# Tile loads of 1 MB into pair slots, single-row sources spread by TensorE, and 22 tiles on the full array, in a decoder layer on 8 cores

## The diff under test

- The ring has 12 slots of two tiles (1 MB). The first 24 loads fill their halves with single tiles, with a semaphore for each half. From tile 18 on a load brings two tiles, one contiguous block [128, 2048] in memory, and waits until both tiles that its slot held are done; the last two tiles of the stream are single loads into one slot.
- Three pair slots lie over the mixer's x buffers (`more`, from tile 68 on) and six over the memory's buffers (`over_mem`), of which two join at tile 114 and four at tile 130, each with a wait on what frees it.
- The mask (4 KB) and the last gain and shift (8 KB) are loaded as single rows; TensorE spreads them over the partitions with a matmul against a row of ones, and ScalarE and VectorE copy them out of PSUM. Before, the transfers repeated the row for every partition (512.5 KB and 4 x 128 KB).
- 22 of the tiles 57 to 113 are applied as one matmul of 128 columns for a block instead of two of 64.
- 14 instead of 18 matmuls at the start; in the last mixer step the scan of channel block 6 stands ahead of the guard of block 7; the memset of z stands after the scores; x's last 512 KB come as two blocks of their own.

```diff
@@ -98,32 +98,46 @@
 
 
 
-SLOTS = 22
-MORE = 6
-JOIN = 72
-PARTS = 1
-PW = TW // PARTS
-LOADS = ([("x", 0), ("w", 0), ("x", 1), ("x", 2), ("x", 3)] + [("w", t) for t in range(1, 6)]
-         + [("g", 0)] + [("w", t) for t in range(6, 22)] + [("g", 1)] + [("w", t) for t in range(22, N_ALL)])
-
-
-X_PIECES = ((0, 2), (2, 4), (4, 6), (6, 7), (7, 8))
-X_STARTS = [k0 for k0, _ in X_PIECES]
+SLOTS = 12
+MORE = 3
+OVER_MEM = 6
+SINGLES = ([("x", 0), ("w", 0), ("x", 1), ("x", 2), ("x", 3)] + [("w", t) for t in range(1, 6)]
+           + [("g", 0)] + [("w", t) for t in range(6, 18)] + [("g", 1)])
+N_SINGLE = sum(kind == "w" for kind, _ in SINGLES)
+LAST_PAIR = N_ALL - 2
+LOADS = SINGLES + [("pair", t) for t in range(N_SINGLE, LAST_PAIR, 2)] + [("w", LAST_PAIR), ("w", LAST_PAIR + 1)]
+
+
+JOINS = {68: range(SLOTS, SLOTS + MORE), 114: (SLOTS + MORE, SLOTS + MORE + 1),
+         130: range(SLOTS + MORE + 2, SLOTS + MORE + OVER_MEM)}
+X_CHUNKS = 3
+X_STARTS = [0, 2, 4, 6, 7]
+X_ENDS = [2, 4, 6, 7, 8]
 X_OF_CHUNK = (1, 2, 3, 5)
 
 
 def slots():
 
-    order, held, found = list(range(SLOTS)), {}, []
-    for at in range(len(LOADS)):
-        if at == JOIN:
-            order = list(range(SLOTS, SLOTS + MORE)) + order
-        slot = order.pop(0)
-        order.append(slot)
-        before, count = held.get(slot, (None, 0))
-        count += LOADS[at][0] != "x"
-        found.append((slot, before, count))
-        held[slot] = (at, count)
+    assert len(SINGLES) == 2 * SLOTS
+    order, held, found, counts = [], {}, {}, {}
+    for at, (kind, t) in enumerate(SINGLES):
+        pair, half = divmod(at, 2)
+        counts[pair, half] = int(kind != "x")
+        found[kind, t] = (pair, half, (), counts[pair, half])
+        held[pair] = held.get(pair, ()) + ((kind, t),)
+    order = list(range(SLOTS))
+    for kind, t in LOADS[len(SINGLES):]:
+        if kind == "w" and t == LAST_PAIR + 1:
+            found[kind, t] = (pair, 1, (), 0)
+            counts[pair, 1] = counts.get((pair, 1), 0) + 1
+            found[kind, t] = (pair, 1, (), counts[pair, 1])
+            continue
+        order = list(JOINS.get(t, ())) + order
+        pair = order.pop(0)
+        order.append(pair)
+        counts[pair, 0] = counts.get((pair, 0), 0) + 1
+        found[kind, t] = (pair, 0, held.get(pair, (("new", pair),)), counts[pair, 0])
+        held[pair] = (("w", t), ("w", t + 1))
     return found
 
 
...
+FULL = {N_SCO + (8 * i + 4) // 3 for i in range(22)}
+
+def build(nc, xt, xh, memt, memn, stream, single, gates, params, rows, masks, out):
     with ExitStack() as ctx:
         def sb(name, shape, dt=F32):
...
@@ -239,20 +264,25 @@
             prod = t1("prod", [P, N68])
             cv = t1("cv", [P, N66])
         later = ctx.enter_context(ExitStack())
-        more = later.enter_context(nc.sbuf_tensor("more", [P, MORE, TW], F32))
+        more = later.enter_context(nc.sbuf_tensor("more", [P, MORE, 2 * TW], F32))
         dev_gain = later.enter_context(nc.sbuf_tensor("dev_gain", [P, KC, N66 + 2], F32))
         folded = later.enter_context(nc.sbuf_tensor("folded", [P, FOLD, 2], F32))
         with ExitStack() as region:
+            def t_mem(name, shape, dt=F32):
+                return region.enter_context(nc.sbuf_tensor(name, list(shape), dt))
+            mem_t = t_mem("mem_t", [P, KC, NM])
+            mem_n = t_mem("mem_n", [P, NM // P, D])
+            mt_hi = t_mem("mt_hi", [P, KC, NM], F32R)
+            mt_lo = t_mem("mt_lo", [P, KC, NM], F32R)
+            mn_hi = t_mem("mn_hi", [P, NM // P, D], F32R)
+            mn_lo = t_mem("mn_lo", [P, NM // P, D], F32R)
+        over_mem = later.enter_context(nc.sbuf_tensor("over_mem", [P, OVER_MEM, 2 * TW], F32))
+        with ExitStack() as region:
             def t2(name, shape, dt=F32):
                 return region.enter_context(nc.sbuf_tensor(name, list(shape), dt))
-            mem_t = t2("mem_t", [P, KC, NM])
-            mem_n = t2("mem_n", [P, NM // P, D])
-            mt_hi = t2("mt_hi", [P, KC, NM], F32R)
-            mt_lo = t2("mt_lo", [P, KC, NM], F32R)
-            mn_hi = t2("mn_hi", [P, NM // P, D], F32R)
-            mn_lo = t2("mn_lo", [P, NM // P, D], F32R)
             qt_hi = t2("qt_hi", [P, KC, ROWS], F32R)
-            qt_lo = t2("qt_lo", [P, KC, ROWS], F32R)
+            with ExitStack() as over:
+                qt_lo = over.enter_context(nc.sbuf_tensor("qt_lo", [P, KC, ROWS], F32R))
             z = t2("z", [P, KC, PAD + ROWS])
             probs = t2("probs", [P, NG, NM])
             pt_hi = t2("pt_hi", [P, NM // P, ROWS], F32R)
...
@@ -430,59 +469,70 @@
 
         def loaded(kind, t):
 
-            slot, count = place(kind, t)
-            return stream_loaded[slot], count
-
-        def slot_of(i):
-            return ring[:, i, :] if i < SLOTS else more[:, i - SLOTS, :]
+            pair, _, which, count = place(kind, t)
+            return (second_loaded if which else stream_loaded)[pair], count
+
+        def pair_at(i):
+            if i < SLOTS:
+                return ring[:, i, :]
+            return more[:, i - SLOTS, :] if i < SLOTS + MORE else over_mem[:, i - SLOTS - MORE, :]
+
+        def x_chunk(i):
+            return slice(X_STARTS[i], X_ENDS[i])
 
         def x_piece(i):
 
-            k0, k1 = X_PIECES[i]
+            k0, k1 = X_STARTS[i], X_ENDS[i]
             c0 = k0 % 2 * S
             return at_place("x", k0 // 2)[:, c0:c0 + (k1 - k0) * S]
 
         def at_place(kind, t):
-            return slot_of(place(kind, t)[0])
+            pair, half, *_ = place(kind, t)
+            return pair_at(pair)[:, half * TW:(half + 1) * TW]
+
+
+        FREE = {SLOTS + i: (tile_done, n_lru(KC - 1) + 1) for i in range(MORE)}
+        FREE |= {SLOTS + MORE + i: w for i, w in enumerate(((memlo_ready, 2), (memlo_ready, 4), (scores_done, NG),
+                                                            (scores_done, NG), (z_done, KC), (z_done, KC)))}
 
         block = ctx.enter_context(nc.Block())
 
         @block.sync
         def _(sp):
-            src = {"w": stream, "g": gates}
-
-            def load(at):
-                kind, t = LOADS[at]
-                slot, before, _ = RING[at]
-                if before is not None:
-
-                    held, h = LOADS[before]
+
+            def clear(kind, t):
+                for held, h in RING[kind, t][2]:
                     if held == "x":
                         sp.wait_ge(xlo_ready, X_OF_CHUNK[h])
                         sp.wait_ge(xw_ready, X_OF_CHUNK[h])
+                    elif held == "g":
+                        sp.wait_ge(gwlo_ready, h + 1)
+                    elif held == "w":
+                        sp.wait_ge(tile_done, h + 1)
                     else:
-                        sp.wait_ge({"w": tile_done, "g": gwlo_ready}[held], h + 1)
-                elif slot == SLOTS:
-                    sp.wait_ge(tile_done, n_lru(KC - 1) + 1)
-                for i in range(PARTS):
-                    cols = slice(i * PW, (i + 1) * PW)
-                    sp.dma_start(slot_of(slot)[:, cols], src[kind][t * PARTS + i]).then_inc(stream_loaded[slot], 16)
-
-            def load_x(i):
-                k0, k1 = X_PIECES[i]
-                c0 = k0 % 2 * S
-                sp.dma_start(x_piece(i), xt[k0 // 2][:, c0:c0 + (k1 - k0) * S]).then_inc(x_loaded[i], 16)
-
-            for at in range(len(LOADS)):
-                kind, t = LOADS[at]
+                        sp.wait_ge(*FREE[h])
+
+            def load(kind, t):
+                clear(kind, t)
+                pair = RING[kind, t][0]
+                if kind == "pair":
+                    sp.dma_start(pair_at(pair), stream[(t - N_SINGLE) // 2]).then_inc(stream_loaded[pair], 16)
+                else:
+                    src = gates[t] if kind == "g" else single[t if t < N_SINGLE else N_SINGLE + t - LAST_PAIR]
+                    sp.dma_start(at_place(kind, t), src).then_inc(loaded(kind, t)[0], 16)
+
+            def load_x(t):
+                for i, k0 in enumerate(X_STARTS):
+                    if k0 // 2 == t:
+                        sp.dma_start(x_piece(i), xt[t] if t < X_CHUNKS else xh[k0 % 2]).then_inc(x_loaded[i], 16)
+
+            for kind, t in LOADS:
                 if kind == "x":
-                    for i, (k0, _) in enumerate(X_PIECES):
-                        if k0 // 2 == t:
-                            load_x(i)
+                    load_x(t)
                     if t == 3:
                         sp.dma_start(par[:, :], params).then_inc(par_loaded, 16)
                 else:
-                    load(at)
+                    load(kind, t)
             for i in range(2):
                 sp.wait_ge(y_ready, 2)
                 sp.dma_start(out[:, i * HALF:(i + 1) * HALF], y[i * OWN:(i + 1) * OWN, :]).then_inc(out_stored, 16)
@@ -505,13 +555,19 @@
                     ins = mm(o[c:c + COLS], w[:, c:c + COLS], rhs, start=first, stop=last)
                 return ins
 
+            def product(n, o, w, rhs, first, last):
+
```

(122 more changed lines are left out.)

2 lines of the change are left out of this document (removed).

## The program it belongs to

```python
proj = x @ w_in                                   # 1024 -> 7 x 1024
lru_gate, lru_in, sc_b, sc_c, sc_h, g_lru, g_sc = split(proj, 7)
u = causal_dwconv(lru_in, lru_conv_w) + lru_conv_b
h = rg_lru(u, w_rgate, b_rgate, w_igate, b_igate, lru_lambda)   # scan over positions
y_lru = (gelu(lru_gate) * h) @ w_lru_out
y_sc = (sc_b * causal_dwconv(sc_c * sc_h, sc_conv_w)) @ w_sc_out
merged = sigmoid(g_lru + b0) * y_lru + sigmoid(g_sc + b1) * y_sc
x = layer_norm(ALPHA * x + merged @ w_mix_out, ln1)
q = x @ w_q;  k = mem @ w_k;  v = mem @ w_v       # 4 heads of 256
x = layer_norm(ALPHA * x + (softmax(q k / 16) v) @ w_xo, ln2)
gate = causal_dwconv(x @ w_ffn_gate, ffn_conv_w) + ffn_conv_b
x = layer_norm(ALPHA * x + (gelu(gate) * (x @ w_ffn_up)) @ w_ffn_down, ln3)
```

## Baseline

| what | value |
|---|---|
| time, median of 2 runs | 342.86 us (341.57 to 344.14) |
| profiled execution, its own time | 339.38 us |
| its span on the slowest core (core 0) | 337.6 us |
| spans of the other cores | 328.6 to 337.0 us |
| granted TensorE clock, cores 0, 1, 6, 7 | 0.883, 0.878, 0.892, 0.884 of full speed |
| granted TensorE clock, cores 2 to 5 | 0.946, 0.969, 0.959, 0.958 |
| busy share of the span | PE 86%, PEld 73%, DVE 42%, ACT 38%, POOL 4% |
| transfers | 103.83 MB, mean 308 GB/s; weight queue busy 90.1% of 16 engines' span |

### Its profile

The page is one execution under the profiler, slowest core; times in us unless marked ns, Lnnn a source line. Parts: engine busy times, 40 slices in busy tenths (PEclk is TensorE's granted clock), DMA queues, the critical chain, the costliest instruction groups (busy, mean ns, idle before and its releaser), DMA issues.

```text
span 337.6 us, 10745 instructions; the slowest of 8 cores (328.6 to 337.6 us)
## 1 busy us (share of the span) xinstructions
PE 291.8 (86%) x4882; PEld 246.1 (73%) x4882; DVE 143.1 (42%) x300; ACT 128.8 (38%) x237; POOL 12.9 (4%) x42
## 2 busy tenths in 40 slices
PE   7788979999998997966979769797599999999872
PEld 7477868798988897956968669697587676677431
DVE  2667437887766747661135622320241402220203
ACT  4625647757484744720105411212023512321400
POOL 0052000000000000000011000000020000000000
PEclk9999979888888886887768888799989999999997
DMA  7999999999999999999999999918999999999961
GB/s 205 313 325 334 344 328 330 329 348 322 346 320 305 340 334 342 332 301 325 348 331 334 323 309 347 319 49 281 310 334 308 342 336 325 337 324 327 334 231 31
DMA packets 28604, 103.83 MB, mean 308 GB/s; under 512 B 3216, under 2 KB 3344, under 8 KB 28304
## 3 DMA queue, kind: packets, MB, share of 16 engines
q1 hardware_dynamic: 27808, 100.01, 90.1%
q10 hardware_dynamic: 752, 3.15, 2.8%
HBM read 102.88 MB, written 0.26 MB: 306 GB/s over the span
## 4 chain that ended last, share of the span: by engine, by line
PE 73%; DMA 9%; issue 8%; DVE 5%; ACT 3%; SPq 1%; DVEq 0%
PE ps L505 38%; PE ps L519 8%; PE ps L520 7%; PE ps L521 7%; DMA more<-in_stream 6%; PE ps L699 5%; PE ps L724 4%; DMA ring<-in_stream 3%; PE ps L708 2%; PE ps L597 1%; SPq L474 1%; DVE hst L1070 1%; DVE lw_lo L1000 1%; ACT lw_hi L794 1%; DVE binp L1069 0%
## 5 line engine op out<-in xcount | busy, mean ns | idle before, releaser
L505 PE MATMUL ps<-act,ring 128*64 128x68 f32 x1856 | 69.3, 238 | 17.6 <-issue 15.3
L505 PEld LDWEIGHTS ps<-act,ring 128*64 128x64 f32 x1856 | 65.8, 150 | 21.6 <-issue 19.8
L505 PEld LDWEIGHTS ps<-xw,ring 128*64 128x64 f32 x1536 | 52.8, 152 | 8.7 <-issue 8.6
L505 PE MATMUL ps<-xw,ring 128*64 128x68 f32 x1536 | 54.5, 239 | 5.2 <-issue 5.2
L519 PE MATMUL ps<-x_hi,lw_hi 128*128 128x512 f32 x64 | 27.2, 425 | 5.4 <-DVE lw_lo L1000 5.1
L520 PE MATMUL ps<-x_lo,lw_hi 128*128 128x512 f32 x64 | 26.5, 414 | 0.8 <-issue 0.8
L521 PE MATMUL ps<-x_hi,lw_lo 128*128 128x512 f32 x64 | 26.3, 411 | 0.0
L519 PEld LDWEIGHTS ps<-x_hi,lw_hi 128*128 128x128 f32 x64 | 13.1, 205 | 10.0 <-DVE lw_lo L1000 4.4
L1032 DVE SCALAR_TENSOR_TENSOR u<-ps,par,u 128x511 f32<-128x511 f32 (+2 forms) x24 | 18.0, 748 | 3.4 <-ACT u L839 2.8
L699 PE MATMUL ps<-ring,act 128*64 128x512 f32 x72 | 17.6, 596 | 0.4 <-issue 0.3
L521 PEld LDWEIGHTS ps<-x_hi,lw_lo 128*128 128x128 f32 x64 | 13.1, 205 | 3.8 <-issue 1.0
(11 more groups left out here) (198 smaller groups left out, 443.4 us busy)
## 6 DMA issues: line engine op xcount, KB each, us to landing
ring<-in_stream SPq DMA_DIRECT2D x154, 512.0 KB, 17.7
more<-in_stream SPq DMA_DIRECT2D x30, 512.0 KB, 14.4
ring<-in_xt SPq DMA_DIRECT2D x3, 512.0 KB, 7.3
ring<-in_gates SPq DMA_DIRECT2D x2, 512.0 KB, 17.2
mem_t<-in_memt ACTq DMA_DIRECT2D x1, 1024.0 KB, 10.9
mem_n<-in_memn ACTq DMA_DIRECT2D x1, 1024.0 KB, 15.3
mask<-in_masks ACTq DMA_DIRECT2D x1, 512.5 KB, 9.4
ring<-in_xt SPq DMA_DIRECT2D x2, 256.0 KB, 10.8
```

The source lines that it names most:

```text
L505: ins = mm(o[c:c + COLS], w[:, c:c + COLS], rhs, start=first, stop=last)
```

## On the chip

Faster: a run takes 4.9% less time than it did.

| | before | after |
|---|---|---|
| time, median of all runs | 341.31 us (337.83 to 344.14, 10 runs) | 328.56 us (322.32 to 339.47, 11 runs) |
| ratio (324.4 to 341.3 us) | | 0.951, 95% interval 0.9449 to 0.9572 |
| profiled execution: time, spans of the 8 cores | 339.38 us; 328.6 to 337.6 us | 325.12 us; 318.7 to 321.7 us |
| granted clock of the 8 cores | 0.878 to 0.969 | 0.963 to 0.987 |

The change makes the kernel faster.

The account below looks back on a forecast made before the run. The prediction saw two close limits, the weight stream and TensorE's path. From 342.9 us it took 3.6, 1.5 and 1.7, with full tiles' cost and clock cancelling, to 336.1; it said 336.5 us, range 328 to 344.

Parts of the forecast that it names:

- the full-array tiles: In 22 tiles, 704 of 9,764 instructions saved; 7% of 23.6 us idle time, if that is instruction supply: 1.7 us gained.
- the two limits: Whole kernel: the weight stream, busy nearly throughout on the slow-clock core, and TensorE's path, said to lie close together.
- a quicker stream: At the kernel's end, 310 to 330 us: TensorE's 3.6 us of idle time taken as the whole gain.
- an earlier scan: End of the mixer: the scan moved ahead of the guard shortens it by about 1.5 us.
- 23.6 us of unexplained idle time: TensorE's idle time: if it is instruction supply, 7% of it, 1.7 us, is saved by the full-array tiles.
- a cost of 6.6 us: TensorE in the full-array tiles: some 0.3 us more for a tile, 6.6 us, cancelled by the clock.
- the prediction's case for a slower kernel: Full-array matmuls don't overlap weight loads: 26 us on TensorE's path, about 362 us; chance 0.09 for slower by over 2%.
- a less throttled clock: Slowest core, clock 0.73 to 0.81 in the full-tile stretch: less throttling gives back the 6.6 us.
- Fewer, larger loads at an unchanged rate bring nothing more.: Weight stream: larger loads leave the transfer rate unchanged, so they add no gain.
- the added slots: In attention, 220 to 230 us: slots over the memory's buffers let the stream run on, recovering 7.5 us of transfer.
- The last load: End of the weight stream: the last tile can land some 10 us earlier, little of it on TensorE's path.
- the shorter loads of single rows: In the stream: single rows take away about 1 MB, 3 us at 320 GB/s.

## Looking back

### Why the direction was right and the size was not

**The main cause.** Two limits stood close together, and the change moved both: TensorE starved of instructions in the middle of the kernel, and the weight stream held to 329 GB/s by rows of 4 KB. Moving one alone gives little. With the full-array tiles alone put into the kernel before, the time fell by 0.8% (334.96 us, ratio 0.9924), since TensorE then waited for the stream. With all else of the change but no full tiles, the one run in which no core had a low clock took 337.25 us, within the 335.4 to 338.6 us of the kernel before. Together they give 324.4 us, and the last weights land at 310.1 to 311.6 us instead of 320.0 to 329.1. The prediction named the two limits, but gave a quicker stream 3.6 us, an earlier scan 1.5 us and the full-array tiles 1.7 us, and forecast 336.5 us, 1.9% less; the measured ratio is 0.951 (some 0.962 against the kernel before with no core at a low clock, an estimate). Two terms of its sum were mis-sized: the full-array tiles, and the rate of the stream, which it held unchanged.

**The full-array tiles.** The prediction set them at a gain of 1.7 us by spreading 23.6 us of unexplained idle time over all instructions, and let a cost of 6.6 us cancel against the clock. Mechanism right, size and place wrong: the idle time is local, a wait for instructions (77 of 78 such stops on eight cores ended 1.1 to 1.8 us after a block of instructions had landed). Between 137 and 210 us a block of 256 instructions arrived about every 7 us and, where it held narrow work alone, that was only 4.0 us of it, so TensorE stopped for 2.2 to 3.9 us after it, and the next narrow matmuls sometimes ran at half clock (granted 0.54; 5.63 us instead of 4.00). In that stretch work may be made slower for nothing if it uses fewer instructions. A full tile costs 0.91 us more (1.93 against 1.02), 20 us for all 22, more than the 6.6 us assumed and close to the 26 us of the prediction's case for a slower kernel, 362 us; yet with them TensorE was busy for 87.3 of 90 us from 146 to 236 on one core, and the feed-forward part began earlier (ScalarE read its first up result at 239.7 to 247.7 us on the eight cores, against 250.5 to 260.7 before). With all tiles narrow again the waits on issue rose from 7 to 10 us to 31 to 41 us. The case for a slower kernel failed because it summed a cost on TensorE's path without asking what was idle there.

**The clock.** The prediction let a less throttled clock, 0.73 to 0.81 on the slowest core, pay back the full tiles' cost. Part of it was the half clock behind the stops, most of which went with them. The lasting 0.81 of cores 0, 1, 6 and 7 in the first profile is another thing: it comes and goes between executions of both kernels. It makes some of the measured 4.9%: run again beside the experiments the kernel before took 335.4 to 338.6 us (median 337.3) with no such core, against 341.3 us in the first measurement. The kernel after's 324.4 us against 337.3 us are 3.8%, an estimate across two measurements, and still twice the forecast.

**"Fewer, larger loads at an unchanged rate bring nothing more."** This step of the prediction failed: the rate rose from 329 to 338 GB/s. Splitting each load into two with rows of 4 KB took it back to 327 GB/s, the last packet landed 8 us later, and the kernel took 330.89 us instead of 324.4 (ratio 0.9821 against some 0.962). A packet of 8 KB took 309 ns, two of 4 KB took 318.

**The gap in attention.** In attention TensorE uses no tile; on the slowest core before, the ring of slots was then full and the rate fell to 80 GB/s between 220 and 230 us. The prediction gave the added slots 7.5 us of transfer for that, and 3.6 us of time with the rest of the stream. Without them the kernel took 326.27 us (ratio 0.9675), and the stream ended 2 to 4 us later with no dip at all. The full tiles alone, put into the kernel before with its 28 slots, had no dip either (no 5 us from 200 to 240 us below 249 GB/s on any core). But the deep dip stood only on the four cores whose clock was low (9 to 100 GB/s in the lowest 5 us; 218 to 311 on the other four), and neither of these two profiles has such a core. So the 7.5 us were read from a core in a state that the change doesn't act on, and whether the full tiles or the higher clock removed the dip there isn't shown; the added slots were not needed for it.

**The last load.** The prediction had it land some 10 us earlier, 7.5 from this gap and 3 from the shorter loads of single rows. On the cores with a clock over 0.94 it did land 8 to 12 us earlier (320.0 to 322.0 us before), but that is luck: 8 us came from the rate, which the prediction held unchanged, and 2 to 4 us from the slots.

**The end of the path.** The prediction read 3.6 us of idle time between 310 and 330 us as all that a quicker stream could give. That holds with TensorE's pace left as it was: with the quicker stream and no full tiles the last weights landed at 312.7 to 316.3 us and the cores ended 11 to 20 us behind them. What it missed is that every core before already ended 8.5 to 8.6 us after its last load landed, the shortest way from there to the end. So a quicker TensorE gains little alone (0.8%), and once it is quicker each microsecond of the stream counts in full (8 us in the kernel with split loads).

**Left open.** The single rows, the earlier scan and the shorter start were not run alone. Nor were load size and row length told apart. Pairs of cores fall to a low clock more often in some kernels: beside the experiments in 13 of 24 runs without full tiles (the kernel before and the change without them), in 5 of 5 with 11, in 1 of 18 with 22 and no added instructions; but the kernel after, measured earlier, had them in 5 of 12. Whether the full tiles make them rarer isn't shown. Why a block of instructions takes 7 us to come isn't settled either.

### What to carry to other kernels

Where TensorE stops after every 256 instructions and the profile names no releaser, compare the stops with the transfers of the instruction queue: if it resumes each time just after one has landed, fewer instructions are worth more than faster ones, and slower but larger matmuls may be free. Don't spread idle time over the whole program by share; price it in the stretch where it lies. And when two limits lie within a few per cent, sum the gains on each path separately: here one alone gave 0.8% or less, both together some 4%.

### What the runs showed of the hardware

- Eight 128 x 128 blocks against 68 moving columns took 1.02 us as pairs of 64-column matmuls (2.04 us for two tiles) and 1.93 us as 128-column ones, both at clock 1.00.
- Transfers from memory into partitions in loads of 1 MB with rows of 8 KB ran at 334 to 340 GB/s on each of 8 cores at once (60 to 146 us; after, without the added slots and without full tiles), in loads of 512 KB with rows of 4 KB at 325 to 332.
- Instruction blocks of 16,384 bytes arrived every 7 us in the busy stretch, and 77 of 78 stops of TensorE on eight cores ended 1.1 to 1.8 us after one had landed.
- Four instructions that only test set semaphores, ahead of each full matmul, raised a full tile from 1.93 to about 3.4 us at clock 1.00, some 46 ns for each of the 32 ((3.4 - 1.93) / 32, an estimate).
